# Outer products of the retention states, two contraction steps later in the next head's first unit

## The edit

In the first unit of heads 1 to 3 the four groups are issued after the high matmuls of contraction steps 3, 5, 7 and 9, where it was 1, 3, 5 and 7 (the ninth and tenth hold low matmuls alone). Their order, banks and number stay, as do the programs of all other engines; the groups of the last head's states lie elsewhere and do not move.

```diff
             def new_of_head_before(k):

-                if k < KT and k % 2 == 0:
-                    new_four(h - 1, k // 2)
+                if k in (2, 4, 6, 8):
+                    new_four(h - 1, k // 2 - 1)
```

## What the kernel has to compute

```python
def step(s, inp):                                   # retention, one chunk
    qi, ki, vi = inp
    scores = jnp.einsum('bhik,bhjk->bhij', qi, ki) * decay_mat
    inner = jnp.einsum('bhij,bhjv->bhiv', scores, vi)
    cross = jnp.einsum('bhik,bhkv->bhiv', qi * q_decay, s)
    s_new = chunk_decay * s + jnp.einsum('bhjk,bhjv->bhkv', ki * k_decay, vi)
    return s_new, inner + cross
...
proj = h @ w_in                                     # q, k, v, g of all heads
...
return (o * jax.nn.silu(g)) @ w_out, s_fin          # s_fin is an output too
```

## Baseline

| | us |
|---|---|
| time, median of 3 runs | 656.53 (655.43 to 656.62) |
| the profiled execution, its own time | 655.03 |
| its span in the trace | 653.2 |
| TensorE busy, whole span | 609.8 (93%) |
| VectorE busy, whole span | 359.3 (55%) |
| TensorE busy from 100 to 330 us | 223.59 |

### Its profile

How to read it: one execution, slowest core, us unless ns; L and a number is a source line. 1 busy time by engine, 2 the same in 40 slices (tenths; PEclk the granted TensorE clock), 3 DMA queues, 4 the chain that set the end, 5 groups by cost and what they waited for, 6 DMA issues and landing times. The chain is left out here.

```text
span 653.2 us, 11319 instructions
## 1 busy us (share of the span) xinstructions
PE 609.8 (93%) x4307; PEld 374.1 (57%) x4307; DVE 359.3 (55%) x714; ACT 231.3 (35%) x476; POOL 212.4 (33%) x239
## 2 busy tenths in 40 slices
PE   6999999999999999998999999999999988659996
PEld 5666646664666467643467756677644555444542
DVE  3343637563745475537544723445797974783823
ACT  4345133623352435213223625545134246231010
POOL 0060028011801180204184358999810012020000
PEclk9899999999999999999999999999999999787999
DMA  8998374987589658894996643553999999999993
GB/s 294 379 388 308 129 258 160 322 323 258 178 303 338 244 200 321 313 376 164 317 330 232 244 152 129 184 193 127 381 392 399 407 408 406 410 399 409 401 363 112
DMA packets 82193, 190.28 MB, mean 291 GB/s; under 512 B 4119, under 2 KB 12583, under 8 KB 82012
## 3 DMA queue, kind: packets, MB, share of 16 engines
q1 hardware_dynamic: 80484, 183.70, 76.3%
q0 software_dynamic: 1120, 4.46, 1.9%
q10 hardware_dynamic: 536, 1.41, 0.6%
HBM read 167.14 MB, written 22.41 MB: 290 GB/s over the span
## 5 line engine op out<-in xcount | busy, mean ns | idle before, releaser
L541 POOL TENSOR_TENSOR weights_low<-ring,weights_high 128x512 fp32r<-128x512 f32 x96 | 123.6, 1327 | 79.6 <-PE bank L788 46.4
L1371 ACT ACTIVATE weights_high<-ring 128x1024 fp32r<-128x1024 f32 x84 | 86.6, 1055 | 100.3 <-PE bank L807 63.6
L799 PE MATMUL bank<-weights_high,h_high 128*128 128x512 f32 x272 | 109.6, 403 | 0.0
L799 PE MATMUL bank<-weights_high,h_low 128*128 128x512 f32 x272 | 106.9, 393 | 0.0
L807 PE MATMUL bank<-weights_low,h_high 128*128 128x512 f32 x272 | 83.4, 404 | 1.4 <-DVE weights_low L541 1.3
L799 PEld LDWEIGHTS bank<-weights_high,h_high 128*128 128x128 f32 x272 | 51.1, 188 | 26.3 <-issue 15.0
L807 PEld LDWEIGHTS bank<-weights_low,h_high 128*128 128x128 f32 x272 | 49.2, 188 | 16.8 <-DVE weights_low L541 4.2
L541 DVE TENSOR_TENSOR weights_low<-ring,weights_high 128x512 fp32r<-128x512 f32 x72 | 44.8, 686 | 23.3 <-PE bank L788 11.9
L799 PEld LDWEIGHTS bank<-weights_high,h_low 128*128 128x128 f32 x272 | 51.2, 188 | 11.0
L1889 DVE TENSOR_TENSOR partial_low<-bank,partial_high 128x512 fp32r<-128x512 f32 x26 | 17.9, 688 | 61.4 <-ACT partial_high L1322 35.1
L1949 DVE SCALAR_TENSOR_TENSOR ring<-ring,bank 128x512 f32<-128x512 f32 x64 | 41.8, 685 | 13.4 <-PE bank L982 9.7
(11 more groups left out here) (262 smaller groups left out, 980.9 us busy)
## 6 DMA issues: line engine op xcount, KB each, us to landing
ring<-in_w_ada SPq DMA_DIRECT2D x12, 2048.0 KB, 13.6
ring<-in_cache_k SPq DMA_DIRECT2D x40, 512.0 KB, 8.1
ring<-in_cache_v SPq DMA_DIRECT2D x40, 512.0 KB, 10.2
ring<-in_w_ret_in SPq DMA_DIRECT2D x8, 2048.0 KB, 11.2
ring<-in_state_ret SPq DMA_DIRECT2D x32, 512.0 KB, 9.8
out_state_sample<-ring SPq DMA_DIRECT2D x32, 512.0 KB, 6.7
ring<-in_w_moba_in SPq DMA_DIRECT2D x8, 2048.0 KB, 9.0
arena<-in_cache_k SPq DMA_DIRECT2D x24, 512.0 KB, 10.7
```

The lines of the kernel that those rows point to most:

```text
L541: tensor_tensor(w_low[:, slot, k, :], ring[:, slot, k * CH:(k + 1) * CH], high[:, k, :].bitcast(F32), ALU.subtract).then_inc(low_ready[LOW ...
L799: pe.matmul(o[i][:, :], xs[p][i][:, k, :], high[:, k, :], start=k == 0 and p == 0, stop=False)
L1371: nc.scalar.activation(w_high[u[0] == "moba"][:, 2 * i:2 * i + 2, :].rearrange("p a b -> p (a b)"), w[:, 2 * i * CH:(2 * i + 2) * CH], ACT ...
```

## Measured

New time over old: 1.0066, so slower.

The change makes the kernel slower: 660.47 us (658.54 to 664.71) against 656.19 us (654.98 to 656.62), a ratio of 1.0066 with a 95% interval of 1.0046 to 1.0087. The two profiled executions are 658.54 and 655.03 us, 3.5 us apart.

A forecast was written before the change was run, and what follows sets the result against it. TensorE was taken to bound the kernel where the change acts. With the gain already spent, three heads losing 1.0 to 1.2 us each give 3.2 us, taken as 2.7 for queue sharing: 659.2 us, range 655.8 to 661.0.

The forecast's parts named there:

- The price: Heads 1 to 3: later even states delay the third unit's load 2.8 us; TensorE resumes about 1.2 us later per head.
- slack of 1.5 us: ScalarE's second conversion of the third unit: could have followed at 251.1 but ran at 252.67, so 1.5 us to spare.
- a load that shares the queues less: Third unit's load in heads 1 to 3: shares the queues a little less, so 2.7 us taken instead of 3.2.
- The gain: First unit, heads 1 to 3: second group no longer waits for VectorE to empty banks; 0.5 us per head, 1.5 in all.
- From the heads to the end: After the heads: TensorE carries the 2.7 us loss to the end of the kernel.
- The other side: Third unit's load still lands within the slack, so only the stall goes: 655.1 us; no chance of its own given.

## Looking back

### Why the prediction was right

**The main cause** of the slower time is the later load of each head's third weight unit. The moved second group finishes the states of the even sequences later, their stores and the load that reuses their slot follow 2.7 to 2.8 us later in each head, and ScalarE, which works in program order, makes the second unit's partial sum wait behind the first conversions (the high halves) of the late unit. VectorE's last two low weights stand behind that sum, and TensorE waits for them: 1.40, 1.67 and 1.12 us in heads 1 to 3 where it had waited 0.24, 0.24 and 0.61. The second units grew by 3.1 us in all. With the load made later and no outer product moved the kernel took 661.43 us; about 1.0 us of its profiled execution is a fall of the granted clock to 0.51 behind the longest wait. With the first two groups put back, so that the load leaves at its old time, the second units took 18.18, 18.18 and 18.55 us as before, and the kernel 657.95 us, 0.55 us more in each first unit, where the last two groups now stood too close. With the load as late as changed but the partial sum copied ahead of the conversions the kernel took 653.98 us, against 653.70 with that exchange and no other change. So the load is sufficient for the loss, and ScalarE's order is the link through which it acts.

**The price** (each head about 1.0 to 1.2 us, 3.2 in all, from the later load less a slack of 1.5 us on ScalarE) was right in mechanism and sum: 1.17, 1.45 and 0.51 us, 3.1 together. The heads differ because the loads do: from issue to first conversion it took 10.08 us in head 1 (9.90 before, where the conversion waited for TensorE and not for the load), 10.28 in head 2 (9.85 before) and 9.37 in head 3 (9.99 before). The 0.5 us that was then taken off for a load that shares the queues less was not there in two of three heads.

**The gain** (0.5 us per head, because the second group no longer waits for its banks) is the step that failed. The first unit takes 16.75 us as before. The wait changed its place: a group that finishes states takes VectorE 3.19 us, one that does not 2.48, and the third group now comes 3.4 us behind a group that finishes states; it waits 0.35 us, and the fourth, 2.8 us behind the third, is stretched from 0.51 to 0.72 us: its last product starts only when the third group's evictions have ended, at 243.5 us. Together that is as much as the 0.5 us that went. It did not harm the forecast, since the resumption of TensorE had been worked out from the landing of the load, whatever came before.

**From the heads to the end** the forecast let TensorE carry the loss through unchanged. That holds for layer 0: in the profiled executions the sample rows' product of line 1187, early in layer 1, starts 3.0 us later (472.75 against 469.72). Behind it the distance changes: 4.4 us at line 1107 (540.19 against 535.76), behind a wait of 1.90 us for a load of cache pages that had been 1.04; 1.7 us at line 1178 (597.07 against 595.36); 3.5 us at the end. In that stage TensorE waits for such loads and for VectorE (the longest wait 6.52 us, before 7.28), and its granted clock was 0.83 before (550 to 600 us) and 0.86 in the changed kernel (553 to 603 us), where it was 1.00 in the heads. So the 3.5 us of this pair are the heads' 3.1 us and what layer 1 added and gave back. The medians differ by 4.3 us, with an interval of 3.0 to 5.7, where the forecast had 2.7; that is why the time is 1.3 us above the 659.2 us forecast. The profiled execution of the changed kernel is the fastest of its six; what its slower executions have beyond the 3.1 us no trace shows.

**The other side** (the later load lands within the slack, 655.1 us) did not come: the slack of 1.5 us was smaller than the delay of the first conversion, which was 2.1 us in head 3 counted from the start of the head.

The Trainium skill, "Perfetto Trace Analysis", section "Tensor Engine Instruction (MATMUL, LD_WEIGHTS)", states that ScalarE, VectorE and GpSimd are strict first-in, first-out queues. The trace agrees: the copy at 256.60 us, whose own input had been there since the sample product of 245.53 us ended (247.45), ran only behind the conversions that began at 254.69. The Trainium skill, "DMA: Bandwidth & Descriptors", section "Anatomy of one DMA — SWDGE (gpsimd) path", says that DMA engines do not wait on semaphores and that any such wait happens on the issuing sequencer before the transfer is sent off. For SyncE's queue, another path than that section's, the trace agrees: the load leaves at 245.32 us, 4.6 us behind the last eviction of the even states, and SyncE's wait ahead of the three loads of this kind, 11.3 us in all, was ended by the landing of their stores.

### What to carry to other kernels

When work that frees a buffer is moved, follow the buffer: from the eviction to the store, to the load that takes the slot, and to the first engine that reads it, and look there for other work that stands behind in program order. An engine in order should do what is ready and wanted soon ahead of what waits for a transfer; exchanging two such pieces was worth 0.3 to 0.8% here (656.66 to 653.70 us), and with it the moved products cost 0.3 us, no more than the noise, where they had cost 4.3. A bank wait that goes at one group may come back at the next, so the gain is to be read over the whole unit and not from the one row.

### What was not expected

A wait costs more than the idle time of the row that shows it. The second units before carry 0.24, 0.24 and 0.61 us of idle time ahead of their last low products, but without the wait they are 0.56, 0.54 and 0.91 us shorter, 0.3 us more each: the matmuls ahead of the wait and between the two late weights also run with gaps that the busy time covers (in head 1 the late pair begins 0.86 us after the pair ahead of it, where two pairs without a wait lie 0.47 us apart, and the row shows 0.24 us of that as idle).

A wait can also cost behind its end. With the load alone made later TensorE stood still for 2.27 us in head 2, and 1.4 us after it had resumed its granted clock fell to 0.51 for 3.5 us; that made the transposes there about 1.0 us longer.
